# A streaming RG-LRU and pooling layer on eight cores: second tile's x loads without a wait, and a new order of the queues

## The edit

The load of blocks 4 and 5 no longer waits for the third pair of W_in. The order lists of all five engines are new. In the opening ScalarE now squares blocks 0 and 1 ahead of the softplus (it was the other way round), GpSimd makes its constants ahead of all loads and issues the two halves of W_ple between the sixth and tenth pairs (they were behind the tenth), and TensorE runs its 20 filling matmuls ahead of the broadcast of the norm's row, and some of the second tile's transposes between the first tile's projections. The bank that the last W_ple product frees is waited for with another count. The rest of the lists, for the later tiles and the end, is reordered throughout without any step added or taken away; only the openings are shown.

```diff
         def x_load(a):
             x, s_in, _ = x_buf(a)
-            if a in (4, 5):
-                at.wait_ge(*w_sem(2))
             if a in (6, 7):
                 at.wait_ge(s_u, 2 * (a - 6) + 2)
...
         def pl(q, hf, b):
...
-            out = seat(at, "pl", 2 * q + hf, b)
+            out = seat(at, "pl", 2 * q + hf, b, 66 + 2 * hf if q == 32 else None)
...
# TensorE
-        norm_row(0, 1); fill(20, 2); turn_u(0, 0); turn_u(0, 1, 3); turn_u(1, 0, 4); turn_u(1, 1, 5)
-        xl_block(0, 6, 7); turn_u(2, 0, 0); turn_u(2, 1, 1); xl_block(1); xl_block(2); turn_u(3, 0, 2)
-        turn_u(3, 1, 3); xl_block(3); gl(0, 4); gl(1, 5); ml(0, 6); ml(1, 7); gp(0, 0); gp(1, 1); xp(0, 0, 2)
-        xp(0, 1, 3); gates(0, 4, 5); gates(1, 6, 7); turn_u(4, 0, 2); turn_u(4, 1, 3); mp(0, 4); turn_u(5, 0, 5)
...
+        fill(20, 0); norm_row(1, 2); turn_u(0, 0); turn_u(0, 1, 3); xl_block(0, 4, 5); turn_u(1, 0, 6)
+        turn_u(1, 1, 7); xl_block(1); turn_u(2, 0, 0); turn_u(2, 1, 1); xl_block(2); turn_u(3, 0, 2); turn_u(3, 1, 3)
+        xl_block(3); gl(0, 6); gl(1, 4); ml(0, 5); ml(1, 7); turn_u(4, 0, 0); gp(0, 1); turn_u(4, 1, 2); gp(1, 3)
+        xp(0, 0, 6); turn_u(5, 0, 4); turn_u(5, 1, 5); xp(0, 1, 7); turn_u(6, 0, 0); turn_u(6, 1, 2); gates(0, 6, 4)
+        mp(0, 5); mp(1, 7); turn_u(7, 0, 0); turn_u(7, 1, 2); gates(1, 6, 4); xl(2, 0); xl(3, 2); gl(2, 6); ml(2, 4)
...
# ScalarE
-        vectors(); softplus(); x_square(0); x_square(1); x_square(2); ut_low(0); ut_low(1); x_square(3); ut_low(2)
-        ut_low(3); xl_out(0); xl_out(1); gl_out(0); gl_out(1); x_square(4); cast(0); ml_out(0); x_square(5); cast(1)
-        ml_out(1); x_square(6); x_square(7); xp_out(0, 0); xp_out(0, 1); r_out(0); r_out(1); ut_low(4); i_out(0)
...
+        vectors(); x_square(0); x_square(1); ut_low(0); softplus(); x_square(2); ut_low(1); x_square(3); ut_low(2)
+        ut_low(3); xl_out(0); xl_out(1); x_square(4); gl_out(0); gl_out(1); cast(0); ml_out(0); cast(1); x_square(5)
+        ml_out(1); ut_low(4); x_square(6); xp_out(0, 0); ut_low(5); x_square(7); xp_out(0, 1); ut_low(6); r_out(0)
...
# GpSimd
-        head(0); head(1); w_gates(0); w_load(0); w_load(1); w_load(2); w_load(3); half(); w_load(4); x_head(0, 0)
-        x_head(0, 1); p_load(0); p_load(1); constants(); w_gates(1); w_load(5); w_load(6); w_load(7); w_load(8)
-        rstd_x(0); rstd_x(1); rstd_x(2); rstd_x(3); tail(0); head(2); tail(1); head(3); rstd_x(4); rstd_x(5); head(4)
-        rstd_x(6); rstd_x(7); x_head(1, 0); x_head(1, 1); x_head(0, 2); x_head(0, 3); tail(2); w_load(9); tail(3)
-        head(5); w_ple(0); w_ple(1); w_load(10); w_load(11); w_load(12); tail(4); head(6); tail(5); tail(6)
...
+        half(); constants(); head(0); w_gates(0); w_load(0); w_load(1); w_load(2); w_load(3); w_load(4); head(1)
+        w_gates(1); w_load(5); w_ple(0); w_load(6); w_load(7); rstd_x(0); w_load(8); w_ple(1); x_head(0, 0)
+        x_head(0, 1); p_load(0); p_load(1); rstd_x(1); rstd_x(2); rstd_x(3); tail(0); tail(1); rstd_x(4); head(2)
+        head(3); head(4); rstd_x(5); rstd_x(6); rstd_x(7); x_head(1, 0); x_head(1, 1); x_head(0, 2); x_head(0, 3)
+        tail(2); w_load(9); tail(3); head(5); w_load(10); w_load(11); w_load(12); tail(4); head(6); tail(5)
...
# SyncE
         x_load(0); x_load(1); x_load(2); x_load(3); final_norm(); x_load(4); x_load(5); x_load(6); x_load(7)
-        w_back(4); pool_weights(); wpg_load(0); w_back(5); wpg_load(1); wpg_load(2); wpg_load(3); w_back(6); w_back(7)
+        w_back(4); pool_weights(); w_back(5); wpg_load(0); wpg_load(1); wpg_load(2); wpg_load(3); w_back(6); w_back(7)
```

More of the change, by code:

```diff
@@ new lines, in _ @@
+        xl(28, 5); co(7, 0, 1); co(7, 1, 2); pg(6, 0, 4); pg(6, 1, 6); gates(26, 5, 1); gl(26, 2); gl(27, 7)
+        pg(7, 0, 3); pg(7, 1, 0); pl(7, 0, 4); pl(7, 1, 6); mp(26, 5); mp(27, 1); pool_map(25, 2); pool_map(26, 7)
+        xl(29, 3); gates(27, 0, 4); xp(3, 2, 6); co(8, 0, 5); pl(8, 0, 1); co(8, 1, 2); co(9, 0, 7); gp(27, 3)
+        pl(8, 1, 0); pool_map(27, 4); gl(28, 6); co(9, 1, 5); xp(3, 3, 2); ml(28, 7); ml(29, 6); mp(28, 5)
+        pg(8, 0, 2); pg(8, 1, 3); pg(9, 0, 7); gp(28, 1); gp(29, 0); gates(28, 6, 2); gl(29, 4); pl(9, 0, 3)
@@ new lines, in _ @@
+        pl(11, 0, 5); gp(32, 2); xl(35, 7); mp(33, 1); ml(34, 4); co(12, 0, 3); co(12, 1, 0); pg(11, 0, 6)
+        pg(11, 1, 7); gp(33, 1); gates(34, 4, 3); ml(35, 2); gl(34, 5); pl(11, 1, 0); pl(12, 0, 6); gates(35, 7, 1)
+        pl(12, 1, 4); pool_map(32, 3); pool_map(33, 2); pool_map(34, 5); co(13, 0, 0); gp(34, 7); mp(34, 1)
+        co(13, 1, 3); co(14, 0, 2); co(14, 1, 0); gp(35, 1); pg(12, 0, 3); mp(35, 2); gl(35, 0); pool_map(35, 7)
+        xl(36, 3); xl(37, 6); pg(12, 1, 2); xp(4, 2, 0); gl(36, 5); gl(37, 4); gp(36, 3); gp(37, 6); ml(36, 1)
@@ new lines, in _ @@
+        gl(63, 2); ml(60, 1); ml(61, 4); gates(60, 5, 0); ml(62, 6); ml(63, 7); gp(60, 1); gp(61, 4); gp(62, 3)
+        gp(63, 2); mp(60, 5); gates(61, 0, 6); gates(62, 7, 1); mp(61, 4); co(24, 0, 5); gates(63, 3, 0)
+        pool_map(60, 6); co(24, 1, 7); pool_map(61, 2); gl(64, 1); pool_map(62, 4); mp(62, 5); mp(63, 3); xp(7, 2, 0)
+        xp(7, 3, 6); pl(24, 0, 7); xl(64, 2); xl(65, 1); ml(64, 4); xl(66, 5); gl(65, 3); xl(67, 0); gl(66, 6)
+        ml(65, 2); ml(66, 1); ml(67, 4); xp(8, 2, 3); xp(8, 3, 6); gl(67, 5); pg(24, 0, 2); gates(64, 1, 4)
@@ new lines, in _ @@
+        pg(24, 1, 5); gates(65, 2, 4); co(25, 0, 7); gp(64, 1); gates(66, 0, 5); pl(24, 1, 2); pool_map(63, 4)
+        xl(68, 7); gates(67, 1, 0); gp(65, 5); xl(69, 2); co(25, 1, 4); pool_map(64, 7); gp(66, 1); gp(67, 3)
+        mp(64, 6); mp(65, 0); mp(66, 5); mp(67, 4); pl(25, 0, 2); pl(25, 1, 7); pool_map(65, 1); gl(68, 6); ml(68, 0)
+        pg(25, 0, 3); pg(25, 1, 5); ml(69, 4); gl(69, 1); gl(70, 2); gates(68, 7, 6); xl(70, 0); xl(71, 3)
+        co(26, 0, 5); ml(70, 4); gates(69, 1, 2); co(26, 1, 7); co(27, 0, 6); gl(71, 0); pool_map(66, 5)
@@ L709, in _ @@
+        pg(29, 0, 1); pg(29, 1, 4); co(31, 1, 7); pl(31, 0, 6); pg(30, 0, 3); pg(30, 1, 0); co(32, 0, 1); pl(31, 1, 5)
+        pl(32, 0, 4); pl(32, 1, 7); co(32, 1, 2); pg(31, 0, 3); pg(31, 1, 0); turn_u2(1); pq(0, 6); pq(1, 5); pq(2, 2)
+        pq(3, 3)
     @block.scalar
@@ new lines, in _ @@
+        ut_low(3); xl_out(0); xl_out(1); x_square(4); gl_out(0); gl_out(1); cast(0); ml_out(0); cast(1); x_square(5)
+        ml_out(1); ut_low(4); x_square(6); xp_out(0, 0); ut_low(5); x_square(7); xp_out(0, 1); ut_low(6); r_out(0)
+        i_out(0); ut_low(7); r_out(1); i_out(1); xl_out(2); xl_out(3); gl_out(2); ml_out(2); gl_out(3); cast(2)
+        gp_out(0); cast(3); i_out(2); r_out(2); xp_out(1, 0); xp_out(1, 1); i_out(3); r_out(3); wpg_scale(0)
+        decays(0, 4); xl_out(4); mp_out(0); mp_out(1); wpg_scale(1); gl_out(4); xl_out(5); square(0); square(1)
@@ new lines, in _ @@
+        square(2); square(3); ml_out(3); roots(0, 4); mp_out(2); xl_out(6); ml_out(4); gp_out(1); cast(4); cast(5)
+        wpg_scale(2); gl_out(5); r_out(4); ml_out(5); mp_out(3); x_square(8); gp_out(2); gp_out(3); i_out(4)
+        wpg_scale(3); r_out(5); x_square(9); gl_out(6); i_out(5); gl_out(7); ml_out(6); ml_out(7); xl_out(7)
+        wpg_scale(4); wpg_scale(5); gp_out(4); gp_out(5); xp_out(0, 2); cast(6); cast(7); ml_out(8); mp_out(4)
+        mp_out(5); r_out(6); r_out(7); i_out(6); i_out(7); decays(4, 8); xl_out(8); xp_out(0, 3); xl_out(9)
@@ new lines, in _ @@
+        x_square(10); square(4); square(5); xl_out(10); square(6); square(7); ml_out(9); roots(4, 8); x_square(11)
+        mp_out(6); mp_out(7); gl_out(8); cast(8); wpg_scale(6); gp_out(6); xp_out(1, 2); gl_out(9); wpg_scale(7)
+        cast(9); r_out(8); gp_out(7); i_out(8); ml_out(10); xp_out(1, 3); i_out(9); xl_out(11); ml_out(11); r_out(9)
+        gl_out(10); gp_out(8); cast(10); cast(11); gl_out(11); i_out(10); r_out(10); r_out(11); ml_out(12); i_out(11)
+        decays(8, 12); ml_out(13); square(8); mp_out(8); square(9); xl_out(12); gl_out(12); xl_out(13); square(10)
@@ new lines, in _ @@
+        square(11); mp_out(9); roots(8, 12); gp_out(9); gp_out(10); mp_out(10); cast(12); gl_out(13); cast(13)
+        mp_out(11); gp_out(11); gp_out(12); gp_out(13); xl_out(14); x_square(12); r_out(12); i_out(12); mp_out(12)
+        x_square(13); r_out(13); gl_out(14); xl_out(15); i_out(13); mp_out(13); ml_out(14); gl_out(15); cast(14)
+        ml_out(15); gp_out(14); cast(15); i_out(14); gp_out(15); r_out(14); xl_out(16); i_out(15); r_out(15)
+        decays(12, 16); xl_out(17); square(12); mp_out(14); mp_out(15); square(13); ml_out(16); square(14)
@@ new lines, in _ @@
+        xp_out(2, 0); xp_out(2, 1); square(15); cast(16); roots(12, 16); x_square(14); x_square(15); gl_out(16)
+        r_out(16); xl_out(18); cast(17); gl_out(17); gl_out(18); r_out(17); i_out(16); i_out(17); ml_out(17)
+        xl_out(19); xl_out(20); gl_out(19); ml_out(18); x_square(16); ml_out(19); cast(18); cast(19); r_out(18)
```

(114 more changed lines are left out.)

675 lines of the change are left out of this document (258 added, 417 removed).

## The computation

```python
u = rmsnorm(x, norm_mix)
xl, gl, xp, gp, ml, mp = split(u @ w_in)          # w_in: 1024 x 5632
xc = causal_conv(xl)                              # width 4
h  = rg_lru(xc)                                   # r, i = sigmoid(xc @ w_rg_a), sigmoid(xc @ w_rg_i); scan over frames
lru_out  = h * silu(gl)
pool_out = (multi_pool(xp) @ w_pool + b_pool) * pool_scale * silu(gp)
merged = sigmoid(ml) * lru_out + sigmoid(mp) * pool_out
x = x + merged @ w_out
x = x + sigmoid(rmsnorm(x, norm_ple) @ w_ple_gate) * (p @ w_ple)
y = rmsnorm(x, final_norm)
```

## Baseline

| what | before |
|---|---|
| time, median of 3 runs (lowest to highest) | 999.7 us (997.81 to 1004.95) |
| the profiled execution's own time | 996.92 us |
| its span on the slowest core, core 3 | 995.2 us |
| spans of the 8 cores | 984.2 to 995.2 us |
| TensorE (PE) busy | 951.5 us, 96% |
| VectorE (DVE) busy | 782.5 us, 79% |
| ScalarE (ACT) busy | 761.3 us, 76% |
| GpSimd (POOL) busy | 321.4 us, 32% |
| DMA, mean over the span | 177 GB/s |
| chain that ended last: PE, DMA | 74%, 14% |

### One profiled run, no edit

How to read it: one execution, slowest core, us unless ns; L and a number is a source line. 1 busy time by engine, 2 the same in 40 slices (tenths; PEclk the granted TensorE clock), 3 DMA queues, 4 the chain that set the end, 5 groups by cost and what they waited for, 6 DMA issues and landing times.

```text
span 995.2 us, 18958 instructions; the slowest of 8 cores (984.2 to 995.2 us)
## 1 busy us (share of the span) xinstructions
PE 951.5 (96%) x4732; PEld 441.4 (44%) x4732; DVE 782.5 (79%) x1245; ACT 761.3 (76%) x1289; POOL 321.4 (32%) x542
## 2 busy tenths in 40 slices
PE   6699999999999999999999999999999999999996
PEld 3244344444444444444444444444444455555443
DVE  3367898979966886887978698695969897798966
ACT  4479899798759667678795877968697879879864
POOL 5223261523421331313513233242416242142332
PEclk9899999999999999999999999999999999999998
DMA  9999998897373886563857178544965565435363
GB/s 191 225 256 226 222 246 209 127 254 212 101 215 96 225 237 168 129 231 109 204 193 218 46 202 257 164 139 98 232 194 155 168 160 176 171 99 163 88 155 120
DMA packets 110122, 176.13 MB, mean 177 GB/s; under 512 B 66113, under 2 KB 70721, under 8 KB 110018
## 3 DMA queue, kind: packets, MB, share of 16 engines
q1 hardware_dynamic: 99504, 155.69, 53.3%
q0 software_dynamic: 10224, 18.94, 12.8%
q10 hardware_dynamic: 290, 0.32, 0.1%
HBM read 149.79 MB, written 29.12 MB: 180 GB/s over the span
## 4 chain that ended last, share of the span: by engine, by line
PE 74%; DMA 14%; issue 3%; ACT 3%; SPq 3%; DVE 2%; POOL 0%; POOLq 0%; ACTq 0%; DVEq 0%
PE psum L481 50%; PE psum L593 10%; PE psum L575 9%; DMA ring<-win_bf 7%; DMA ring<-w_in 3%; PE psum L584 2%; DMA xc<-xp 2%; SPq L1711 1%; DMA wout<-w_in 1%; PE psum L555 1%; PE psum L557 1%; DMA ut<-ub 1%; PE psum L566 1%; SPq L1677 1%; DVE ti L1199 0%
## 5 line engine op out<-in xcount | busy, mean ns | idle before, releaser
L481 PE MATMUL psum<-ut,ring 128*128 128x512 bf16 (+1 forms) x2896 | 589.6, 360 | 11.7 <-DMA ring<-win_bf 7.5
L481 PEld LDWEIGHTS psum<-ut,ring 128*128 128x128 bf16 x2896 | 267.3, 98 | 320.0 <-issue 27.6
L1062 DVE SCALAR_TENSOR_TENSOR acc<-xw,cvec,acc 128x512 f32<-128x512 f32 (+1 forms) x216 | 141.3, 700 | 29.3 <-ACT acc L736 28.4
L575 PE MATMUL psum<-wout,mg 128*128 128x512 bf16 x512 | 116.9, 379 | 0.4 <-DVE tg L1274 0.4
L593 PE MATMUL psum<-wpg,u2t 128*128 128x512 bf16 x512 | 116.7, 379 | 0.1
L754 ACT ACTIVATE sg<-psum 128x512 f32<-128x512 f32 (+1 forms) x144 | 79.3, 566 | 37.2 <-PE psum L481 23.8
L1586 POOL TENSOR_SCALAR small<-small 128x1 f32<-128x1 f32 x98 | 46.1, 470 | 173.4 <-ACT tg L883 73.0
L1589 POOL TENSOR_TENSOR small<-small 128x1 f32<-128x1 f32 x98 | 85.4, 871 | 14.8 <-POOL small L1586 0.4
L575 PEld LDWEIGHTS psum<-wout,mg 128*128 128x128 bf16 x512 | 49.5, 98 | 61.2 <-issue 2.7
L593 PEld LDWEIGHTS psum<-wpg,u2t 128*128 128x128 bf16 x512 | 49.8, 98 | 59.7 <-issue 1.2
L1148 DVE SCALAR_TENSOR_TENSOR tm<-tm,sg 128x512 f32<-128x512 f32 (+1 forms) x72 | 45.9, 642 | 27.1 <-ACT tm L768 19.2
(11 more groups left out here) (132 smaller groups left out, 1363.1 us busy)
## 6 DMA issues: line engine op xcount, KB each, us to landing
ring<-win_bf SPq DMA_DIRECT2D x136, 512.0 KB, 5.5
xc<-xp SPq DMA_DIRECT2D x38, 512.0 KB, 5.0
yp<-xc SPq DMA_DIRECT2D x32, 512.0 KB, 3.8
xa<-xp SPq DMA_DIRECT2D x26, 512.0 KB, 5.8
ring<-w_in POOLq DMA_DIRECT2D x18, 512.0 KB, 16.2
win_bf<-ring SPq DMA_DIRECT2D x14, 512.0 KB, 15.6
wout<-w_in POOLq DMA_DIRECT2D x8, 512.0 KB, 28.8
xc<-w_ple_gate SPq DMA_DIRECT2D x8, 512.0 KB, 17.2
```

Of the source, the lines that this page charges most:

```text
L481: mm = pe.matmul(out, lhsT=wv[:, kc, :], rhs=ut_v(t)[:, kc, :], start=kc == 0, stop=kc == 7)
L575: mm = pe.matmul(out, lhsT=mg_v(t)[:, kc, j * 128:(j + 1) * 128], rhs=wout_v[:, kc, hf * 512:(hf + 1) * 512], start=kc == 0, stop=kc == 7)
L1062: dve.scalar_tensor_tensor(out=seg3(ACC[n % 3], t), in0=xw_v(n)[:, :, 2 - k:w - 1 - k], scalar=CV[:, CW + (2 - k) * 8 + c:CW + (2 - k) * 8 ...
```

## Measured

Change in run time: +0.48%.

The changed kernel takes 1006.33 us (median of 21 runs) against 999.7 us for the kernel before (also 21 runs). The ratio of the undisturbed runs is 1.0048, 95% interval 1.0028 to 1.0067: it is slower by about 4.8 us (0.0048 x 999.7). Each ratio is to the kernel before as it ran in the same session: this result, the first four experiments and the last two are three sessions.

A forecast was written before the change was run, and what follows sets the result against it. TensorE, busy 951.5 of 995.2 us, sets the time; only its idle time in the DMA-limited opening can be won. Terms -8 - 2 + 4 + 2 - 1 = -5 us gave 995 us, between 985 and 1004 us.

The forecast's parts named there:

- The new order of the middle is neutral: Lists behind the opening: the regenerated order of the middle was taken as neutral, with no term in the sum.
- Closing the hole in the opening, -8 us: Opening: second tile's x loads start some 20 us earlier, so TensorE's 7.99 us idle gap all but closes, about -8 us.
- the clock, -2 us: From 25 to 50 us: TensorE's clock, granted 0.86 and not 1.00 over 15.65 us of work, gives -2 us.
- the four terms of the opening: Opening: gap closed -8 us, clock -2 us, third pair later +4 us, squares ahead of the softplus -1 us.
- the forecast's 5 us: Whole kernel: the predicted gain, the sum of all terms, -5 us.
- The third pair later, +4 us: First long projections: one MB of x ahead of the third pair takes about 5 us and delays them, +4 us.
- Squares ahead of the softplus, -1 us: Opening, ScalarE's list: squaring ahead of the softplus is worth about -1 us.
- What is given back, +2 us as new waits for weights: W_ple ahead of later pairs and DMA share 1.02 from 100 to 125 us give back some +2 us.
- The way to a slower kernel, about 1006 us: Early pairs land later by x's 5 us and as much for W_ple; new order adds weight waits; slower by over 1%: 0.10.

The follow-up runs named there:

- the first four experiments: Changed kernel with two x loads earlier 0.9957, two squares later 1.0002, wait put back 0.9985; kernel before with only the wait off 0.9938.
- the last two: Changed kernel unaltered once more, 1003.05 and 999.52 us against 997.71 us before; kernel before, wait off, loads of blocks 10 and 11 late, 1.001.
- the changed kernel's second session: Changed kernel run once more, unaltered, beside the kernel before on one chip: 1003.05 and 999.52 us against 997.71 us.

## Review

### Why the prediction was wrong

**The main cause.** The new SyncE list puts the loads of the third tile's x blocks 10 and 11 behind write-backs that wait for W_in pairs. They land 23.2 to 27.5 us after issue (medians by core; 12.6 to 22.1 us before). ScalarE, whose list has their squares at almost the old places, stands 5.4 to 12.1 us in front of them on every one of the eight cores, and the evictions behind the squares hold up TensorE, by 5.42 us in one piece. From 125 to 150 us TensorE falls 35 weight loads behind the kernel before, one for each matmul of 0.2155 us, so 7.5 us; the whole kernel is 0.48% slower, about 4.8 us. That is shown from three sides: with those two loads alone put earlier, the changed kernel came to 0.9957 of the kernel before; with the squares alone put later, to 1.0002 (an interval that just touches the changed kernel's); and the same two loads put late in the old order, with the wait for the third pair off, raised that kernel from 0.9938 to 1.001.

**"The new order of the middle is neutral": this step failed.** The prediction worked the sum out for the opening only (-5 us, 995 us, range up to 1004 us) and gave the rest of the lists nothing. The stretch that cost the most begins at 125 us. The full change, of which the opening alone is printed, had the new place of both loads in SyncE's list, and the trace before showed DMA share 1.02 from 100 to 125 us, so a load that slips there could be expected to land late. The order and the early second tile cost only together: with the wait put back into the new lists the kernel came to 0.9985 of the time before, the same within its interval.

**Closing the hole in the opening, -8 us, and the clock, -2 us: right as mechanisms.** The transposes' wait of 7.99 us is gone, TensorE works 21.05 instead of 15.65 us from 25 to 50 us, and its clock there is 1.00 instead of 0.86. But the four terms of the opening (-8 - 2 + 4 - 1 = -7 us) were too large together: TensorE's lead at 50 us, estimated from its weight loads by kind, is 3.3 us. By the same estimate it is 2.5 us behind at 25 us, a slower start that no term had. With the wait alone taken away, and all lists old, the lead at 50 us is 4.8 us and the kernel took 0.9938 of the time before, some 6 us less: that part of the change was worth the forecast's 5 us by itself.

**The third pair later, +4 us: near the mark for its landing, too large for TensorE.** The pair landed 2.1 to 4.5 us later on the eight cores, but the four xl products ahead of the first long projection were late themselves, so TensorE waited at most 0.56 us for it (0.44 us on the slowest core, where it had waited 0.91 us before). The fourth and fifth pairs, 4.1 to 6.2 us later, were waited for by 1.66 and 0.86 us on the slowest core. All waits of the long projections for pairs up to 50 us are 1.7 to 3.0 us by core, against 0 to 1.1 us before: some 2 us more.

**Squares ahead of the softplus, -1 us: did not come.** The first square is at 6.93 us instead of 11.86 us, but the first product begins at 18.11 us, 0.5 us later than before, since it waited 5.51 us for the first pair of W_in (5.5 to 7.1 us over the cores; the pair landed 0.9 to 2.2 us later than before), and the last of the four xl products begins 3.2 us later. The lines of the kernel before for these readings:

```profile
11.86 1.04 ACT L843 ACTIVATE ub<-xc 128x1024 bf16<-128x1024 f32 x1
...
17.59 1.05 PE L544 MATMUL psum<-ut,ring 128*128 128x128 bf16 x16
...
23.18 1.05 PE L544 MATMUL psum<-ut,ring 128*128 128x128 bf16 x16 [0.68 <-DVE ut L1244]
```

**What is given back, +2 us as new waits for weights: mis-sized, and not for weights.** The whole lead of 3.3 us was gone at 125 us, and at 100 us TensorE was 6 weight loads (1.3 us) behind. TensorE's waits for ScalarE and VectorE from 50 to 100 us add up to 5.3 us on the slowest core (1.1, 0.8, 0.5, 2.3 and 0.6 us); weights were not among them. In the old order with the wait off, 3.7 of 4.8 us were kept at 125 us. Which step of the new lists makes this difference was not isolated; with the two loads put right its total is small, 0.9957 against 0.9938 with overlapping intervals.

**The way to a slower kernel, about 1006 us: right number, wrong reason.** It had early bytes push the weights back and the new order wait for weights. The first five pairs were pushed back, by up to 6.2 us, but the long projections' waits for them grew by some 2 us only. The removal of the wait alone made the old kernel faster, W_ple stayed early in the kernel that came to 0.9957 with the two loads put earlier, and the decisive wait is for x, by way of ScalarE. That the time is near 1006 us is luck.

**What stays open.** With the wait for the third pair put back into the changed kernel it came to 0.9985: the two loads are issued as late, yet land some 4 us sooner after issue and ScalarE waits only 0.2 to 2.2 us. So in the new lists the late loads hurt in company with the early second tile. At their issue 7 to 9 other transfers of the core are on their way, against 9 to 13 in the changed kernel, which fits the sooner landing; what shortens the queue is not shown. The new count at the last W_ple product and the early W_ple were not tried by themselves.

### What to carry to other kernels

When a diff reorders an in-order queue, look in every stretch with a full DMA for loads that slipped behind something that waits, and for the engine whose list stands still in front of them; the gain in the opening does not tell about the stretch after it. A load that a later stage needs belongs ahead of write-backs that wait for other loads. And a step that needs late data can be put a few steps back in its engine's list: here that alone brought the ratio from 1.0048 to 1.0002, with intervals that just touch.

### What the runs showed of the hardware that was not expected

A load of 512 KB takes several times as long where the DMA is full: the median of this kind of load over the whole changed kernel is 6.3 us, as the page's list of DMA issues shows, but 25.9 and 23.5 us for the two loads issued at 103.0 and 116.5 us on the slowest core.

```profile
xa<-xp SPq DMA_DIRECT2D x26, 512.0 KB, 6.3
```

Where the two loads were issued ahead of the write-backs on the same queue, they landed 14.4 us after issue instead of 24.7 us (medians of two loads, on the slowest core of each run). What else is on its way goes with it: of the 128 x loads of these two blocks (two on each of eight cores, in eight profiles), those issued with 3 to 5 other loads and write-backs of the core still on their way landed 6.1 to 13.4 us after issue, those with 9 or more 17.4 to 28.6 us. The Trainium skill, "DMA: Bandwidth & Descriptors", section "Two DMAs through the same engine are not ordered", says that descriptors within one queue of one DMA engine start in order; these landing times agree with that.

After the change, with the 20 filling matmuls at 1.61 us instead of 10.27 us, the granted clock of the first 25 us is 0.73 instead of 1.00 on cores 0, 1, 3 and 4, a mean of stretches at the lower and the upper level; on cores 2, 5, 6 and 7 it is 1.00. In the changed kernel's second session it is 0.66 on one core and 0.73 on the other seven. No run isolates the filling matmuls. Core 0, before and then after (PE busy, clock, DMA share, GB/s):

```profile
0.00:25.00 25.00, 15.89 (x124) 1.00 0.93 196
```

```profile
0.00:25.00 25.00, 12.68 (x89) 0.73 0.93 210
```
